# Hybrid attention, state-space and expert layer on eight cores: one transfer for the opening's fronts, half of the last chunk in the score buffer, and three smaller moves

## The edit

- The fronts of the two first weight tiles lie side by side in a new input `w_fronts` and come in one transfer, issued ahead of x, into a buffer of the convolution; ScalarE rounds and VectorE cuts both at once, ahead of the first x tile. GpSimd's first small transfers wait for the third x tile. TensorE's six products of each block of x are put in another order, the two tiles interleaved.
- The first half of chunk 18 goes to two seats in the attention's score and probability buffers, free once the last exponentials are taken; it is issued just ahead of chunk 15. The place in the ring where it used to go takes the first half of gate chunk 24, which is thus issued earlier too.
- The first expert number comes from one VectorE instruction that reads and writes whole numbers, instead of three linked ones.
- In the tail ScalarE copies the second half of x2's transposes ahead of its square, and VectorE takes the remainder ahead of the mean.
- At the end the semaphores are released without a clear and without the barrier behind it.

```diff
@@ -63,8 +63,7 @@
         if failure[0] is None:
-            self.nc.clear_and_free_semaphores(self.semaphores)
-            self.nc.all_engine_barrier()
+            self.release([*self.semaphores])
@@ -152,7 +151,8 @@
         self.second_arrived = [ctx.enter_context(nc.semaphore(f"stream_second_arrived{r}")) for r in range(self.RING + 1)]
-        self.apart_arrived, self.early_arrived = (ctx.enter_context(nc.semaphore("stream_" + what)) for what in ("apart_arrived", "early_arrived"))
+        self.apart_arrived, self.early_arrived, self.seat_arrived = (
+            ctx.enter_context(nc.semaphore("stream_" + what)) for what in ("apart_arrived", "early_arrived", "seat_arrived"))
@@ -212,11 +212,33 @@
+    def load_seat(self, engine, weights):
+        at = 0
+        for seat in self.seats:
+            cols = seat.shape[-1]
+            engine.dma_start(seat, weights[LAST_CHUNK * P:(LAST_CHUNK + 1) * P, at:at + cols]).then_inc(self.seat_arrived, 16)
+            at += cols
     def wait(self, engine, c):
-        engine.wait_ge(*self.landing(c))
-        if c not in (0, GATE_CHUNK):
-            engine.wait_ge(self.second_arrived[self.place_of[c]], self.landing(c)[1])
+        if c in (0, GATE_CHUNK):
+            engine.wait_ge(*self.landing(c))
+            return
+        arrived, second = self.landing(c)
+        if c == LAST_CHUNK:
+            engine.wait_ge(self.seat_arrived, 16 * len(self.seats))
+        elif c == AFTER_SEATED:
+            engine.wait_ge(arrived, second - 16)
+        else:
+            engine.wait_ge(arrived, second)
+        engine.wait_ge(self.second_arrived[self.place_of[c]], second)
+    def seated(self, k):
+        first = self.seats[0].shape[-1] // HALF
+        seat, at = (self.seats[0], k) if k < first else (self.seats[1], k - first)
+        return seat[:, at * HALF:(at + 1) * HALF]
@@ -322,8 +344,8 @@
         raw_in = [sem(f"raw_in{b}") for b in range(RAW)]
-        front_in = [sem(f"front_in{b}") for b in range(RAW)]
-        front_high, front_low = sem("front_high"), sem("front_low")
+        fronts = conv[:, 0, 0:2 * FRONT * P].rearrange("p (n c) -> p n c", n=2)
+        front_in, front_high, front_low = sem("front_in"), sem("front_high"), sem("front_low")
         a_in = [sem(f"a_in{b}") for b in range(DEPTH)]
@@ -354,20 +376,19 @@
-            def load_part(n, cols, arrived):
-                sp.dma_start(w_raw[:, n, cols], a["w_xbc"][n * P:(n + 1) * P, cols]).then_inc(arrived[n], 16)
+            def load_back(n):
+                back = slice(FRONT * P, D)
+                sp.dma_start(w_raw[:, n, back], a["w_xbc"][n * P:(n + 1) * P, back]).then_inc(raw_in[n], 16)
+            sp.dma_start(conv[:, 0, 0:2 * FRONT * P], a["w_fronts"]).then_inc(front_in, 16)
             for k in range(KD):
...
                 sp.dma_start(staging[:, k % DEPTH, :], a["x_t"][k * P:(k + 1) * P, :]).then_inc(a_in[k % DEPTH], 16)
-                if k == 0:
-                    for n in two:
-                        load_part(n, slice(0, FRONT * P), front_in)
                 if 1 <= k <= 2:
-                    load_part(k - 1, slice(FRONT * P, D), raw_in)
+                    load_back(k - 1)
                 if k == KD - 1:
@@ -403,6 +424,7 @@
         def _(pool):
+            pool.wait_ge(a_in[2], 16)
             for dst, what in ((rel_bias[:], "rel_bias"), (onehot, "bucket_onehot"), (unseen, "unseen")):
@@ -509,29 +531,30 @@
+                def split_there(what, front, n, k):
+                    if k == 0:
+                        pe.wait_ge(front, 1)
+                    elif k == FRONT:
+                        pe.wait_ge(what, n + 1)
                 for k in range(KD):
-                    if k == 0:
-                        pe.wait_ge(front_high, 1)
+                    split_there(high, front_high, 0, k)
                     pe.wait_ge(a_high, k + 1)
-                    if k == FRONT:
-                        pe.wait_ge(high, 1)
                     multiply_block(0, k, w_hi, h_hi, k == 0, False)
+                    split_there(low, front_low, 0, k)
+                    multiply_block(0, k, w_lo, h_hi, False, False)
+                    split_there(high, front_high, 1, k)
+                    multiply_block(1, k, w_hi, h_hi, k == 0, False)
                     pe.wait_ge(a_low, k + 1)
-                    multiply_block(0, k, w_hi, h_lo, False, False)
-                    if k == 0:
-                        pe.wait_ge(front_low, 1)
-                    if k == FRONT:
-                        pe.wait_ge(low, 1)
-                    mm = multiply_block(0, k, w_lo, h_hi, False, k == KD - 1)
+                    mm = multiply_block(0, k, w_hi, h_lo, False, k == KD - 1)
                     if k == KD - 1:
...
                         rel_rows()
-                    if k == 0:
-                        pe.wait_ge(front_low, 2)
-                    if k == FRONT:
-                        pe.wait_ge(low, 2)
-                    multiply_input(1, k)
+                    multiply_block(1, k, w_hi, h_lo, False, False)
+                    split_there(low, front_low, 1, k)
+                    mm = multiply_block(1, k, w_lo, h_hi, False, k == KD - 1)
+                mm.then_inc(product, 1)
                 sum_squares()
@@ -710,9 +733,9 @@
-            def split_front(n):
-                act.wait_ge(front_in[n], 16)
-                act.activation(w_hi[:, n, 0:FRONT * P], w_raw[:, n, 0:FRONT * P], ACT.Copy).then_inc(front_high, 1)
+            def split_fronts():
+                act.wait_ge(front_in, 16)
+                act.activation(w_hi[:, :, 0:FRONT * P], fronts, ACT.Copy).then_inc(front_high, 1)
@@ -723,14 +746,12 @@
                 act.activation(rstd_col[:], const.ones[:, 0:BLOCKS], ACT.Copy)
+                split_fronts()
                 act.wait_ge(gain_in, 16)
...
                     act.activation(h_hi[:, k, :], part, ACT.Copy, scale=g).then_inc(a_high, 1)
-                    if k == 0:
-                        split_front(0)
-                        split_front(1)
                     if 1 <= k <= 2:
@@ -858,22 +879,26 @@
-            def split_part(n, cols, made, kept):
-                dve.wait_ge(made, n + 1)
-                dve.tensor_tensor(w_lo[:, n, cols], w_raw[:, n, cols], w_hi[:, n, cols].bitcast(F32), ALU.subtract).then_inc(kept, 1)
+            def split_fronts():
+                dve.wait_ge(front_high, 1)
+                dve.tensor_tensor(w_lo[:, :, 0:FRONT * P], fronts, w_hi[:, :, 0:FRONT * P].bitcast(F32), ALU.subtract
+                                  ).then_inc(front_low, 1)
+            def split_back(n):
+                back = slice(FRONT * P, D)
+                dve.wait_ge(high, n + 1)
+                dve.tensor_tensor(w_lo[:, n, back], w_raw[:, n, back], w_hi[:, n, back].bitcast(F32), ALU.subtract).then_inc(low, 1)
             def split_input():
+                split_fronts()
                 dve.wait_ge(gain_in, 16)
...
                                              ).then_inc(a_low, 1)
-                    if k == 0:
-                        for n in two:
-                            split_part(n, slice(0, FRONT * P), front_high, front_low)
                     if 1 <= k <= 2:
-                        split_part(k - 1, slice(FRONT * P, D), high, low)
+                        split_back(k - 1)
                     if k >= 1:
@@ -1100,6 +1125,9 @@
+AFTER_SEATED = GATE_CHUNK + 1
+SEAT_FREE_AT = 3
 BELOW_BIAS = Q_HEADS * KEYS_SEEN // HALF
@@ -1184,6 +1212,8 @@
         mixed_hi, mixed_lo = y_hi[:, 0:KD, :], y_lo[:, 0:KD, :]
+        stream.seats = (score[:].rearrange("p b h k -> p (b h k)"), flat(prob[:, 0, :, :])[:, 0:HALF])
@@ -1252,8 +1282,14 @@
             for c, earlier in stream.follows.items():
-                sp.wait_ge(half_used, earlier)
-                stream.load_part(sp, a["w_stream"], c, 0)
+                if last_use[earlier] == BY_ACT - 1:
+                    sp.wait_ge(exped, KV_HEADS)
+                    sp.wait_ge(probs_turned, SEAT_FREE_AT)
+                    stream.load_seat(sp, a["w_stream"])
+                if c != AFTER_SEATED:
+                    sp.wait_ge(half_used, earlier)
+                    stream.load_part(sp, a["w_stream"], AFTER_SEATED if c == LAST_CHUNK else c, 0)
                 wait_used(sp, earlier)
@@ -1321,7 +1357,7 @@
                 for k in blocks:
-                    mm = pe.matmul(banks[:, o % 2, :], mixed_whole[:, k, :], stream.columns(c, k), start=(k == 0), stop=False)
+                    mm = pe.matmul(banks[:, o % 2, :], mixed_whole[:, k, :], stream.seated(k), start=(k == 0), stop=False)
                 mm.then_inc(half_used, 1)
@@ -2129,11 +2165,12 @@
             act.wait_ge(x1_squared, 2)
-            for half in two:
-                act.wait_ge(x2_made, half + 1)
-                square_half(gated, x2, half, x2_squares).then_inc(x2_squared, 1)
+            act.wait_ge(x2_made, 1)
+            square_half(gated, x2, 0, x2_squares).then_inc(x2_squared, 1)
```

(19 more changed lines are left out.)

## The program it belongs to

```python
def reference(x, p, ...):
    h = rms_norm(x, norm_mix_g)
    q, k, v, z, xbc, dt_raw, g_att, g_ssm = jnp.split(h @ w_in, offsets, axis=-1)
    o_att = window_attention(q, k, v, q_norm_g, k_norm_g, attn_sinks, rel_bias) @ w_o_attn
    o_ssm = ssd_mixer(z, xbc, dt_raw, conv_w, conv_b, dt_bias, a_log, d_skip, ssm_norm_g) @ w_o_ssm
    mixed = jax.nn.sigmoid(g_att) * o_att + jax.nn.sigmoid(g_ssm) * o_ssm
    x = x + mixed @ w_out
    x = x + peer(rms_norm(x, norm_ffn_g), w_peer_q, peer_sub_keys, peer_u, peer_v)
    ple_gate = jax.nn.sigmoid(rms_norm(x, norm_ple_g) @ w_ple_gate)
    return x + (p @ w_ple) * ple_gate

def peer(h, w_q, sub_keys, u_tab, v_tab):
    q = (h @ w_q).reshape(b, L, PEER_HEADS, 2, PEER_HALF)
    s = jnp.einsum('bshkd,hknd->bshkn', q, sub_keys)
    s_top, i_top = lax.top_k(s, PEER_TOPK)                  # 16 of 128 keys, twice
    cand = s_top[..., 0, :, None] + s_top[..., 1, None, :]
    sc, pos = lax.top_k(cand.reshape(..., 256), PEER_TOPK)
    idx = i1 * PEER_N_KEYS + i2                             # 128 experts for each token
    gate = jax.nn.softmax(sc, axis=-1)
    act = jax.nn.gelu(jnp.einsum('thkd,td->thk', u_tab[idx], h)) * gate
    return jnp.einsum('thk,thkd->td', act, v_tab[idx])
```

## Baseline

| | |
|---|---|
| time, median of 3 runs | 909.3 us (906.21 to 912.65) |
| the profiled execution's own time | 890.42 us |
| its span | 888.8 us (cores 882.7 to 888.8) |
| busy share of the span | PE 86%, VectorE 65%, ScalarE 33%, GpSimd 24% |
| DMA | 212.93 MB, mean 240 GB/s |
| chain of waits, by engine | PE 53%, DMA 23%, VectorE 11%, issue 7% |
| last computing instruction, start and length | VectorE at 884.45 us, 0.42 us |
| the three stores of the output, issue to landing | 1.8 to 2.1 us |

### One profiled run, no edit

The page is one execution under the profiler, slowest core; times in us unless marked ns, Lnnn a source line. Parts: engine busy times, 40 slices in busy tenths (PEclk is TensorE's granted clock), DMA queues, the critical chain, the costliest instruction groups (busy, mean ns, idle before and its releaser), DMA issues.

```text
span 888.8 us, 10273 instructions; the slowest of 8 cores (882.7 to 888.8 us)
## 1 busy us (share of the span) xinstructions
PE 761.9 (86%) x3074; PEld 503.4 (57%) x3074; DVE 576.7 (65%) x1012; ACT 290.8 (33%) x511; POOL 212.4 (24%) x190
## 2 busy tenths in 40 slices
PE   8999999999999999999995677775977687767777
PEld 7687888888888767557772233242424243222335
DVE  5688677675766668767948655655656455675554
ACT  7343322212213068668612121311212121321523
POOL 0323310200200000000012444244433343434360
PEclk9999999999999999999996899799898888878899
DMA  7651244210200599999999999999999999999992
GB/s 234 158 166 48 73 142 125 72 43 30 72 24 1 186 295 324 335 297 296 297 335 326 312 328 340 333 319 334 331 333 328 340 326 341 337 325 329 336 334 79
DMA packets 36086, 212.93 MB, mean 240 GB/s; under 512 B 5072, under 2 KB 6960, under 8 KB 14400
## 3 DMA queue, kind: packets, MB, share of 16 engines
q0 software_dynamic: 20448, 138.04, 47.1%
q1 hardware_dynamic: 15440, 74.23, 26.2%
q10 hardware_dynamic: 144, 0.00, 0.0%
HBM read 211.69 MB, written 0.57 MB: 239 GB/s over the span
## 4 chain that ended last, share of the span: by engine, by line
PE 53%; DMA 23%; DVE 11%; issue 7%; ACT 3%; POOL 2%; DVEq 0%; ACTq 0%; POOLq 0%; SPq 0%
DMA peer_rows<-in_peer_uv,peer_expert 19%; PE prefix_odd_banks L472 11%; PE banks L472 11%; PE peer_expert_acc L2021 10%; PE banks L1283 3%; DVE peer_rows L2244 3%; DMA peer_rows<-in_peer_u_v,peer_expert 3%; PE prefix_sums L640 3%; PE prefix_turn L601 2%; POOL peer_rows L1899 2%; PE banks L503 2%; PE banks L1307 2%; PE banks L1309 1%; PE banks L1308 1%; DVE prefix_conv L906 1%
## 5 line engine op out<-in xcount | busy, mean ns | idle before, releaser
L2021 PE MATMUL peer_expert_acc<-peer_rows,peer_diagonal 128*128 128x512 f32 x480 | 249.0, 678 | 97.9 <-ACT peer_diagonal L2113 97.9
L1899 POOL DMA_INDIRECT peer_rows<-in_peer_uv,peer_expert x120 | 145.0, 1208 | 457.7 <-DVE peer_expert L2188 228.2
L2021 PEld LDWEIGHTS peer_expert_acc<-peer_rows,peer_diagonal 128*128 128x128 f32 x480 | 101.9, 219 | 237.5 <-issue 237.5
L2244 DVE SCALAR_TENSOR_TENSOR peer_rows<-peer_rows,peer_h 128x1024 f32<-128x1024 f32 x128 | 155.2, 1225 | 110.8 <-DMA peer_rows<-in_peer_uv,peer_expert 103.1
L2106 ACT ACTIVATE peer_hidden<-peer_hidden 128x4 f32<-128x4 f32 (+1 forms) x44 | 9.0, 204 | 285.1 <-DVE peer_rows L2244 285.1
L472 PE MATMUL banks<-split_input,prefix_w_hi 128*128 128x512 f32 x320 | 89.2, 399 | 1.7 <-ACT prefix_w_hi L715 1.2
L472 PE MATMUL prefix_odd_banks<-split_input,prefix_w_hi 128*128 128x512 f32 x320 | 89.4, 401 | 0.0
L906 DVE SCALAR_TENSOR_TENSOR prefix_conv<-prefix_padded,prefix_taps,prefix_conv 128x1024 f32<-128x1024 f32 x60 | 81.6, 1360 | 6.3
L472 PEld LDWEIGHTS prefix_odd_banks<-split_input,prefix_w_hi 128*128 128x128 f32 x320 | 59.6, 188 | 15.7 <-issue 2.0
L472 PEld LDWEIGHTS banks<-split_input,prefix_w_hi 128*128 128x128 f32 x320 | 59.0, 188 | 16.6 <-issue 3.2
L472 PE MATMUL prefix_odd_banks<-split_input,prefix_w_lo 128*128 128x512 f32 x160 | 50.3, 395 | 0.0
(11 more groups left out here) (393 smaller groups left out, 1144.2 us busy)
## 6 DMA issues: line engine op xcount, KB each, us to landing
stream<-in_w_stream SPq DMA_DIRECT2D x38, 1024.0 KB, 11.9
prefix_w_raw<-in_w_xbc SPq DMA_DIRECT2D x18, 512.0 KB, 3.5
fifth<-in_w_stream SPq DMA_DIRECT2D x8, 1024.0 KB, 6.9
prefix_staging<-in_x_t SPq DMA_DIRECT2D x8, 512.0 KB, 6.4
prefix_staging<-in_w_xbc SPq DMA_DIRECT2D x4, 512.0 KB, 11.8
prefix_staging<-scratch_own_sum POOLq DMA_DIRECT2D x4, 512.0 KB, 5.1
early_chunk<-in_w_stream SPq DMA_DIRECT2D x1, 2048.0 KB, 12.0
peer_rows<-in_peer_uv,peer_expert POOLq DMA_INDIRECT x120, 11.3
```

The lines of the kernel that those rows point to most:

```text
L1899: pool.indirect_dma_start(rows[:, r, :], None, a["peer_uv"], bass.IndirectOffsetOnAxis(ap=expert[:, slot:slot + 1], axis=0)).then_inc(gath ...
L2021: mm = pe.matmul(expert_acc[:, half, :], diagonal[:, slot % DIAGONALS, :], rows[:, slot % RING, D + half * HALF:D + (half + 1) * HALF], st ...
L2244: dve.scalar_tensor_tensor(out=u, in0=u, scalar=1.0, in1=h[:], op0=ALU.mult, op1=ALU.mult, accum_out=hidden[:, slot:slot + 1]).then_inc(do ...
```

## Expected

TensorE bounds the opening, after its first inputs, and the mixing stage; DMA bounds the expert gathers. Gains of 0.8 + 1.8 + 0.4 + 0.1 + 1.0 = 4.1 us off 909.3 us give 905.2 us, between 900.0 and 910.5 us.

## Timing with the edit

New time over old: 1.0171, so slower.

| | before | with the change |
|---|---|---|
| first set, 22 executions each: median | 909.13 us | 905.9 us |
| first set: lowest | 887.95 us | 903.5 us |
| first set: ratio | | 1.0171 (1.0152 to 1.019) |
| second set, 31 and 8 executions: median | 890.39 us | 886.06 us |
| second set: ratio | | 0.9958 (0.9942 to 0.9974) |

In the first set the median falls by 3.2 us, into the range, and the ratio says 1.7% slower. The ratio counts only executions within 1.5% of the same kernel's fastest in which neither half of the chip was over 1% behind the other at a lower clock: of the kernel before only the two at 887.95 and 891.01 us can be among these, with the change it is eleven from 903.5 to 909.28 us, since none of its 22 came lower.

A forecast was written before the change was run, and what follows sets the result against it.

The forecast's parts named there:

- The step that failed: Starting point of the sum: 4.1 us of gains taken off a time before of 909.3 us, giving 905.2 us.
- Opening: Kernel start: fronts in one earlier transfer let TensorE start near 9.2 instead of 9.69 us, regrouped products fill gaps; 0.8 us.
- Half a chunk of weights: Ahead of the expert gathers: 1 MB fetched near 393 us shortens the queue by 3.2 us; 1.8 us taken as gain.
- First expert number in one instruction: VectorE's routing chain around 459.35 us: three linked instructions become one, about 0.4 us off.
- Tail: Near 877.34 us, TensorE waits for the copy, which already starts right behind the transposes; 0.1 us gain.
- Exit: After the last computation at 884.87 us: no clear or barrier, but the store must still land; 1.0 us gain.
- The strongest way to the other side: Mixing stage: extra megabyte delays chunks, TensorE waits 3.2 us, later square delays last sigmoid about 1 us; 911 us, no separate chance.

## Afterwards

### Why the prediction held by its median and missed by its ratio

The prediction gave 905.2 us from a sum of five gains, 4.1 us in all, and within 1% of the time before as the likely outcome. The median of 22 executions was 905.9 us against 909.13 us, 3.2 us less. The ratio was 1.0171 (1.0152 to 1.019), on the other side of the 0.9955 that was forecast.

**The cause of that ratio is a drop of TensorE's granted clock, the share of 2.4 GHz that it is given, and not the work that the change adds or takes away.** The drop costs an execution about 20 us or more, and the ratio compares executions of the kernel before that were free of it with executions of the changed kernel that had it. In the profiled execution with the change, cores 4 and 5 ended at 881.8 and 882.7 us at a mean clock of 0.94, below the 887.0 and 885.7 us of the same cores before; six other cores took 898.2 to 905.2 us at 0.90 to 0.91. On core 2 the granted clock was 0.82 from 310 to 390 us and 0.81 from 390 to 450 us, where core 4 had 1.00 in both. The profiled kernel before, at 890.42 us, had no such stretch. Of the 22 timed executions of the kernel before two lay at 887.95 and 891.01 us and the others at 906 us or more; with the change all 22 lay at 903.5 us or more, and all had at least two cores at a mean clock below 0.925. The cores of the first set's executions before are not on record; that those at 906 us or more had the drop is taken from their time.

**The change does not bring the drop on.** In a second set of executions both kernels were mostly free of it: cores at a mean clock below 0.925 were 4 of 64 with the change, in 1 of 8 executions, and 25 of 248 before, in 8 of 31. There the change took 886.06 us against 890.39 us, 0.9958 (0.9942 to 0.9974). With the opening put back as it was and the rest of the change kept, it was 10 of 96, so the fuller opening is not a trigger either. In the profiled execution of the first set the drop began near 16 us on cores 6 and 7, in the opening, but near 64 us on cores 0 and 1 and near 312 us on cores 2 and 3, and it never came on cores 4 and 5. Two of 22 against none of 22 in the first set is a difference that chance can give, though 8 executions do not exclude a small influence of the change on how often the drop comes. What sets how often the drop comes in one set and not in the other stays open.

**The step that failed** is the first: 909.3 us was taken as the time of the kernel whose trace was read. The warning was on the table: the profiled execution took 890.42 us, 19 us less. The three timed executions (906.21 to 912.65 us) ran 16 to 22 us longer than the one whose rows made the sum, and nothing in the rows could say how many executions of the changed kernel would do so. What the runs showed in its place is two levels for either kernel: 890.39 and about 909 us before, 886.06 and 905.9 us with the change, about 4 and 3 us apart at the same level and 15 to 23 us apart across them. The range of 900.0 to 910.5 us holds only while the upper level is met. A chance of 0.03 for slower by over 1% left no room for a clock that differs by 20 us between executions.

That the median came within 0.7 us of the forecast is in part luck. Both medians of the first set lie at the level of the drop, so their 3.2 us compares like with like, as do the 3.55 us between cores without the drop. But the 4.1 us of the forecast was a sum in which one term of 1.8 us was worth nothing and two others, 0.8 and 1.0 us, were worth about twice as much.

The five terms, each against what was measured without the drop. Core medians are those of cores at a mean clock of 0.925 or more; times of stages are means over the 8 cores of one profiled execution of each kernel:

- Opening (the first weights in one earlier transfer, the products in another order), forecast 0.8 us. Under-sized: with only this part taken back, cores took 1.7 us more (884.05 against 882.35 us). The forecast gave most of the gain to an earlier start, 9.69 to 9.2 us as on core 1. In the mean TensorE started only 0.2 us earlier (8.8 against 9.0 us), since on some cores the first x tile now lands behind the weights: core 0 scaled it at 8.27 us instead of 4.65 us and started later than before. The gain is in the gaps behind the start: from the first product to the end of the two tiles it took 23.4 us instead of 25.2 us, and from 12 to 20 us TensorE was busy 7.97 of 8 us instead of 7.25 us. That the new order of the products closes these gaps, rather than the earlier weights, is likely and not shown. The two tiles ended 2.0 us earlier, and 0.4 us of that was given back by x1's completion.
- Half a chunk of weights, 1 MB, fetched earlier into the attention's score buffer, forecast 1.8 us. This is the term that was wrong in its mechanism: alone it measured 1.0005 (0.9988 to 1.0021) and cores at 886.0 against 885.9 us. The forecast priced 1 MB of a saturated resource at 3.2 us and let part of it through. But the share of 0.98 that core 1's DMA engines had at 460 to 470 us was a backlog of weights, moved while the gathers waited for expert numbers. With the backlog a megabyte shorter the share fell to 0.70 in that stretch, and the 3 us became idle DMA time. The first eight gathers are paced by VectorE's search and by GpSimd, which issues one every 1.2 us; the eighth was issued 10.6 us behind the first with and without the megabyte. Freeing the DMA engines ahead of them moved none of this.
- First expert number in one instruction, forecast 0.4 us. Measured 0.55 us: from x1 complete to the number it took 7.08 us instead of 7.63 us on every core; 0.17 us of it was gone by the first dot.
- Tail (ScalarE's copy of the transposes ahead of its square), forecast 0.1 us. Nothing: on core 1 the copy starts 0.92 us behind the last addition to x2 before (875.68 to 876.60 us) and 0.93 us after (870.83 to 871.76 us), and from the copy to the last VectorE instruction it is 7.85 and 7.86 us. The square and its read-out had ended with the transposes, both at 876.50 us, so to put it behind them freed no time.
- Exit (neither clear nor barrier), forecast 1.0 us. Under-sized: 3.92 us behind the last VectorE instruction became 2.27 us, 1.65 us; alone it measured 0.9976 (0.9954 to 0.9999), with cores 1.35 us lower. The Trainium skill, "Runtime: NRT & Kernel Launch", section "The ~15µs preamble/postamble breakdown", lists a reset of the user's semaphores by the runtime itself both ahead of a kernel and behind it, which would make a kernel's own clear a second one; no row here shows that reset.

By stage, 2.0 - 0.4 in the opening and mixing stages, 0.55 - 0.17 in the search and 1.65 at the exit make 3.6 us, close to the 3.55 us between the core medians (885.9 and 882.35 us). The gathers, 406.4 against 405.7 us with a spread of 4 to 6 us between cores, add nothing that can be told from noise.

The strongest way to the other side was given as stream data delayed in the mixing stage, 911 us. That did not happen: with the half chunk in the score buffer as the only change, TensorE on core 1 was busy 10.00 of 10.00 us at 390 to 400 and 400 to 410 us, as before. The clock was not among the ways considered.

### What to carry to other kernels

Before a sum is subtracted from a measured time, compare that time with the profiled execution's own. If they are 2% apart, the measured one contains something that the rows do not show, and a ratio can move by that much with no change in the work; core spans beside core clocks then tell what the kernel itself gained. The megabyte moved ahead of the gathers gained nothing, as the first gathers were not yet waiting behind it. Before such a move, look at what releases a stage's first requests, and not only at the DMA share.

### What the runs showed of the hardware

The drop had not been expected in its form. It takes neighbouring cores in pairs: in the first set with the change, cores 0 and 1, 2 and 3, 4 and 5, 6 and 7 were on the same side of 890 us in all 88 pairs, while the two pairs of a die (cores 0 to 3, 4 to 7) differed in 28 of 44 cases. It also comes at different times. Core 6 had it early, and core 5 of the same execution not at all, as their windows show (core 6 first):

```profile
16.00:20.00 4.00, 4.00 (x17) 3.32 (x16) 4.00 (x4) 4.00 (x5) 0.00 (x0) 0.81 0.74 192
100.00:150.00 50.00, 50.00 (x227) 42.89 (x227) 31.29 (x30) 13.41 (x13) 11.28 (x6) 0.81 0.29 96
310.00:390.00 80.00, 79.69 (x357) 57.27 (x357) 59.88 (x69) 46.04 (x59) 0.00 (x0) 1.00 0.89 300
```

```profile
100.00:150.00 50.00, 50.00 (x261) 41.88 (x261) 36.10 (x36) 13.73 (x14) 9.89 (x4) 1.00 0.49 134
310.00:390.00 80.00, 79.49 (x351) 52.91 (x350) 58.89 (x85) 56.10 (x90) 0.00 (x0) 1.00 0.97 323
```

On core 6 the clock was lower still for a time, 0.74 from 35 to 50 us and 0.77 from 50 to 75 us; what that was stays open. Core 2 of that execution had it from near 312 us, at 0.81; there a 128x512 product took 432 ns in the median against 392 ns on core 4, and its weight load 219 against 188 ns. TensorE had been full ahead of it: 8.00 of 8.00 us at 8 to 16 us on core 6, 5.00 of 5.00 us at 55 to 60 us on core 0, 10.00 of 10.00 us at 300 to 310 us on core 2. But on core 5, which never had it, TensorE was as full: 7.88 of 8.00 us at 8 to 16 us, and 10.00 of 10.00 us at 55 to 65 and at 300 to 310 us. The windows of core 0 while core 2 had it:

```profile
310.00:390.00 80.00, 79.69 (x362) 56.97 (x362) 59.07 (x69) 47.81 (x65) 0.00 (x0) 1.00 0.93 301
390.00:450.00 60.00, 59.70 (x255) 39.21 (x252) 45.27 (x64) 41.51 (x62) 0.00 (x0) 1.00 0.98 311
```

The value 0.81 lies between the two levels of 1.2 and 2.4 GHz. The Trainium skill, "TensorE: Matmul & The Clock Gate", section "Seeing it yourself", names a third level of 13/16, 1.95 GHz, set by a peak-current limiter for a whole die. The level agrees with the granted 0.81; the extent does not, since in 310 to 450 us cores 2 and 3 were at 0.81 to 0.82 while cores 0 and 1 of their die were at 1.00, and the measurement decides.
